# Issuing the activations and the small inputs from ScalarE's queue, and the weight slabs first from SyncE's

## The diff under test

The five transfers that stood at the head of SyncE's program (two halves of x, three small ones between them) and the row of gate biases are issued by ScalarE, ahead of its two tables; SyncE's first issue is the first slab. Nothing else differs.

```diff
         @block.sync
         def _(sp):
-            for n in range(2):
-                k = slice(n * KT // 2, (n + 1) * KT // 2)
-                sp.dma_start(u[:, k, :], x_t[:, k, :]).then_inc(x_in[n], 16)
-                if n == 0:
-                    sp.dma_start(first_rows, rows[:, 0:ROW_GATES]).then_inc(c_in, 16)
-                    sp.dma_start(lane[:, 0:L_IDENT], per_lane[:, 0:L_IDENT]).then_inc(lane_in, 16)
-                    sp.dma_start(mask_row, mask_a[:, 0:A_GROUP, :]).then_inc(mask_in, 16)
-            sp.dma_start(gate_rows, rows[:, ROW_GATES:]).then_inc(rows_in, 16)
             for at, (name, i, width, _) in enumerate(ORDER):
                 if at >= RING:
...
+            for n in range(2):
+                k = slice(n * KT // 2, (n + 1) * KT // 2)
+                act.dma_start(u[:, k, :], x_t[:, k, :]).then_inc(x_in[n], 16)
+                if n == 0:
+                    act.dma_start(first_rows, rows[:, 0:ROW_GATES]).then_inc(c_in, 16)
+                    act.dma_start(lane[:, 0:L_IDENT], per_lane[:, 0:L_IDENT]).then_inc(lane_in, 16)
+                    act.dma_start(mask_row, mask_a[:, 0:A_GROUP, :]).then_inc(mask_in, 16)
+            act.dma_start(gate_rows, rows[:, ROW_GATES:]).then_inc(rows_in, 16)
             act.dma_start(bucket[:], buckets).then_inc(bucket_in, 16)
             act.dma_start(krt[:], trig_mask).then_inc(tables_in, 16)
```

## The program it belongs to

```python
mod = jax.nn.silu(c) @ w_ada[l] + b_ada[l]
shift1, scale1, gate1, shift2, scale2, gate2 = jnp.split(mod[:, None, :], 6, axis=-1)
u = rms_norm(h, g_mix[l]) * (1.0 + scale1) + shift1
proj = u @ w_in[l]
qa, ka, va, q_lat, kv_lat, gpre_a, gpre_b = jnp.split(proj, IN_SPLITS, axis=-1)
y_a = sliding_window_gqa(qa, ka, va, ..., sinks_a[l], rel_bias) @ w_br_a[l]
y_b = latent_attention(q_lat, kv_lat, ...) @ w_br_b[l]
merged = jax.nn.sigmoid(gpre_a) * y_a + jax.nn.sigmoid(gpre_b) * y_b
h = h + gate1 * (merged @ w_out[l])
u = rms_norm(h, g_ffn[l]) * (1.0 + scale2) + shift2
f = (jax.nn.silu(u @ w_ffn_gate[l]) * (u @ w_ffn_up[l])) @ w_ffn_down[l]
h = h + gate2 * f
```

## Where the time went without the edit

| | |
|---|---|
| median of 3 runs | 264.2 us (263.87 to 265.02) |
| profiled execution: its own time | 264.34 us |
| span of its slowest core | 262.6 us (all cores 259.8 to 262.6) |
| TensorE busy | 198.1 us, 75% of the span |
| VectorE busy | 87.4 us, 33% |
| ScalarE busy | 53.7 us, 20% |
| moved by DMA | 85.57 MB, 326 GB/s over the span |
| share of DMA queue q1 (SyncE's) | 96.2% of the 16 engines' span |

### Profiler output for the unedited kernel

The page is one execution under the profiler, slowest core; times in us unless marked ns, Lnnn a source line. Parts: engine busy times, 40 slices in busy tenths (PEclk is TensorE's granted clock), DMA queues, the critical chain, the costliest instruction groups (busy, mean ns, idle before and its releaser), DMA issues.

```text
span 262.6 us, 2340 instructions; the slowest of 8 cores (259.8 to 262.6 us)
## 1 busy us (share of the span) xinstructions
PE 198.1 (75%) x907; PEld 77.3 (29%) x907; DVE 87.4 (33%) x190; ACT 53.7 (20%) x101; POOL 3.2 (1%) x16
## 2 busy tenths in 40 slices
PE   0799849899999899999347484895665766667665
PEld 0333414343234344565011121231111212212124
DVE  1159968530416658990341203110100020100004
ACT  1356422342652142220200004100000010100000
POOL 3000000000000000000000000000000000000000
PEclk9999997999999999999959998699999999999999
DMA  6999999999999999999999999999999999999982
GB/s 153 296 338 345 336 352 337 350 335 348 344 339 337 318 322 328 351 348 337 354 326 327 361 343 343 343 326 326 343 347 334 352 337 338 338 352 337 339 286 70
DMA packets 13535, 85.57 MB, mean 326 GB/s; under 512 B 1648, under 2 KB 2192, under 8 KB 4947
## 3 DMA queue, kind: packets, MB, share of 16 engines
q1 hardware_dynamic: 13254, 85.20, 96.2%
q10 hardware_dynamic: 270, 0.22, 0.3%
HBM read 85.16 MB, written 0.26 MB: 325 GB/s over the span
## 4 chain that ended last, share of the span: by engine, by line
DMA 59%; PE 30%; SPq 4%; DVE 3%; ACT 3%; issue 1%; ACTq 0%
PE bank L758 14%; DMA ring<-w_out 13%; DMA ring<-w_ada 12%; DMA ring<-w_ffn_up 12%; DMA ring<-w_down_end 11%; DMA ring<-w_down 11%; SPq L315 3%; PE bank L850 2%; PE bank L851 2%; PE bank L905 1%; PE bank L963 1%; PE bank L964 1%; PE bank L999 1%; DVE junk L553 1%; PE bank L827 1%
## 5 line engine op out<-in xcount | busy, mean ns | idle before, releaser
L758 PE MATMUL bank<-ring,u 128*64 128x512 f32 (+2 forms) x288 | 64.6, 569 | 19.8 <-DMA ring<-w_ffn_up 10.3
L553 DVE CUSTOM_DVE_ANT_0 junk<-ring,csilu,lane 128x1024 f32<-128x1024 f32 x32 | 41.0, 1283 | 16.6 <-DMA ring<-w_ada 16.1
L758 PEld LDWEIGHTS bank<-ring,u 128*64 128x64 f32 x288 | 23.4, 140 | 58.0 <-issue 18.9
L758 PE MATMUL bank<-ring,fT 128*64 128x512 f32 (+1 forms) x136 | 21.6, 450 | 10.0 <-DMA ring<-w_down 9.6
L735 DVE TENSOR_TENSOR sg<-sg,bank 128x512 f32<-128x512 f32 (+1 forms) x3 | 1.9, 644 | 51.9 <-ACT sg L530 51.9
L758 PE MATMUL bank<-ring,csb 128*64 128x512 f32 x64 | 15.5, 605 | 0.0
L758 PEld LDWEIGHTS bank<-ring,fT 128*64 128x64 f32 x136 | 8.0, 136 | 22.9 <-DMA ring<-w_down 11.8
L532 ACT ACTIVATE fT<-bank 128x512 f32<-128x512 f32 (+1 forms) x3 | 1.7, 563 | 63.6 <-PE bank L1057 63.6
L758 PE MATMUL bank<-ring,oAT 128*64 128x512 f32 x16 | 5.5, 823 | 7.4 <-DMA ring<-w_br 7.2
L765 PE MATMUL bank<-V,ones 1*128 1x512 f32 x4 | 3.7, 1089 | 7.9 <-DMA V<-in_rows 7.9
L395 ACT ACTIVATE u<-u,mod,gs 128x512 f32<-128x512 f32 x8 | 6.5, 814 | 14.7 <-DVE gs L560 14.7
(11 more groups left out here) (189 smaller groups left out, 191.0 us busy)
## 6 DMA issues: line engine op xcount, KB each, us to landing
ring<-w_ada SPq DMA_DIRECT2D x16, 1024.0 KB, 20.8
ring<-w_down SPq DMA_DIRECT2D x9, 1024.0 KB, 30.3
ring<-w_gate SPq DMA_DIRECT2D x8, 1024.0 KB, 26.1
ring<-w_ffn_gate SPq DMA_DIRECT2D x8, 1024.0 KB, 33.1
ring<-w_ffn_up SPq DMA_DIRECT2D x8, 1024.0 KB, 33.7
ring<-w_ga SPq DMA_DIRECT2D x4, 1024.0 KB, 17.7
ring<-w_gb SPq DMA_DIRECT2D x4, 1024.0 KB, 16.4
ring<-w_br SPq DMA_DIRECT2D x4, 1024.0 KB, 25.1
```

The costliest lines, as they stand in the source:

```text
L553: product = nc.vector.tensor_tensor_reduce(out=junk[:], in0=w[:, n * D:(n + 1) * D], in1=csilu[:], scale=1.0, scalar=bcol[:, b_at + at + k ...
L758: last = mm(dst[half * T:(half + 1) * T, 0:n], left, w[:, half * n:(half + 1) * n], start=start, stop=stop)
```

## Timing with the edit

The edit cost 1.3% of the run time.

The changed kernel takes 267.33 us (median of 4 runs, 266.74 to 268.06) against 264.03 us before (4 runs, 263.73 to 265.02). The ratio is 1.0126, 95% interval 1.0100 to 1.0151, so 3.3 us slower; 263.2 us was predicted.

The account below looks back on a forecast made before the run. The prediction took the stream of weights to bound the kernel. A 1.0 us gain at the start, with the later small inputs absorbed by the queue, gave 263.2 us, between 261.8 and 265.0, against 264.03 us measured before.

Parts of the forecast that it names:

- The kernel is bound by the stream of weights, and the end moves only if the stream starts better or runs dry: Whole kernel: DMA engines full from about 2 us on; the end moves only if bytes start sooner, faster, or run dry.
- 1.0 us gained at the start, of at most 2.5: Start of the stream, 2 to 14 us: slabs queued beside x save 1.0 us, somewhat under half the bound.
- the bound of 2.5 us: Start, to 14 us: 3.2 MB moved would take 9.4 us at 340 GB/s, so about 2.5 us could be saved.
- The bucket table lands near 16 us, and 1 to 2 us of delay reach TensorE: Start: table lands behind x, near 16 us; VectorE's slab reductions start some 3 us later, perhaps 1 to 2 reach TensorE.
- The idle time that the prediction leaned on: VectorE's reductions had idle time between them while the last modulation slab arrived, so only part of some 3 us reaches TensorE.
- No landing is shorter than 13.5 us, so the queue absorbs the delay: Slab queue: no slab took under 13.5 us from issue to landing, so the end should not see the delay.
- The strongest other way: Attention stage: x very late, ring-freeing reads slip over 10 us, stream runs dry, 266.5 us; no chance of its own given.
- the 0.10 given to any loss over 0.5%: Whole kernel: chance of slower by over 0.5% was 0.10, within 0.5% 0.54, faster by over 0.5% 0.36.

## Afterwards

### Why the prediction was wrong

The main cause of the 3.3 us: in the changed kernel (numbers of its slowest core) x, the row of c and the bucket table share the DMA engines with slabs from the start and land late (bucket table 25.0 us, 5.4 before; second half of x 21.9 us, 13.4 before). VectorE, which copies that table before anything else, starts its reductions at 28.2 us and not at 17.4; TensorE's attention stage comes 8.0 us later; and SyncE's wait for the buffer of `kv_up`, which is read last in that stage, ends at 89.3 us and not at 81.3. By about that time the queue of slabs is empty, and the DMA engines, which were busy all the time before, stand idle: their share in 88 to 90 us is 0.33 to 0.57 in every core, from 0.94 or more. Between 44 and 124 us the rate fell from 338.6 to 321.4 GB/s (mean of the 8 cores): 17.2 GB/s over 80 us are 1.38 MB, 4.1 us at the old rate, of which 3.3 us show in the time. Three runs carry the chain from late inputs to the hole. With the slabs held back until the first half of x had landed, all else as changed, the time was back at 1.0011 of the kernel before and the hole gone. With only the bucket table late in the old kernel the time was 1.0113 of it, with the hole. With the bucket table early and x later still (second half used at 29.6 us) it was 1.0126, with the hole.

Point by point:

- **The kernel is bound by the stream of weights, and the end moves only if the stream starts better or runs dry.** Right in the main: in each kernel that was slower by over 1% the rate of 44 to 124 us was 320 to 322 GB/s, against 338.6 before, and the changed kernel moved the same 85.57 MB. The rate is not the whole of the time, though: the old kernel with `kv_up` two places later in the stream had 323.1 GB/s there and was only 0.3% slower than the old one.
- **1.0 us gained at the start, of at most 2.5.** Too much. As the mean of the 8 cores the changed kernel had moved 3.51 MB by 14 us and the old one 3.41, so 0.10 MB or 0.3 us at 340 GB/s, and by 44 us next to nothing of it was left (0.02 MB). The old kernel's 3.2 MB, from which the bound of 2.5 us came, were those of one core.
- **The bucket table lands near 16 us, and 1 to 2 us of delay reach TensorE.** This is the step that failed: the table was used at 25.0 us, and VectorE's reductions started 10.8 us late, not 3. The working counted 2 MB of slabs beside 2 MB of x. The queues show that for the first 10 us only (packets, MB, share of the 16 engines; q1 is SyncE's, q10 ScalarE's; first 0 to 10 us of the changed kernel, then 10 to 20 us):

```profile
q1 hardware_dynamic: 141, 1.11, 43.6%
q10 hardware_dynamic: 134, 1.04, 32.7%
```

```profile
q1 hardware_dynamic: 304, 2.06, 66.3%
q10 hardware_dynamic: 304, 1.10, 33.5%
```

From 10 to 20 us both queues moved 304 packets, but SyncE's carried 2.06 MB in them and ScalarE's 1.10. By 20 us the 2.1 MB ahead of the table had only just gone through, beside 3.2 MB of slabs. The second half of x was used at 21.9 us, and the 25 KB table 3.2 us after it. The Trainium skill, *DMA: Bandwidth & Descriptors*, section "Queues, rings and completion order", says that each DMA engine goes round robin between its queues packet by packet; the equal counts agree with it, and in this stretch the split is one of packets and not of bytes. From 25.0 us on VectorE had no slack left: each slab takes it some 2.8 us, it had eight of them and 4.9 us of normalization, and so it ended at 55.3 us. The idle time that the prediction leaned on (VectorE waiting for slabs) was real but small: from the first reduction to the last modulation VectorE took 29.7 us before and 26.9 after, so it took up 2.8 us of the 10.8, and 8.0 us reached TensorE.
- **No landing is shorter than 13.5 us, so the queue absorbs the delay.** Its size was misread. What counts is the slack at one place, the wait for the buffer of `kv_up`, and a landing time has the transfer of the slab itself and the latency in it. That wait ended at 81.3 us. In the changed kernel the engines of the slowest core had work until about 89 us, and the first bytes come over 1 us after an issue (at the start: issue at 0.82 us, nothing moved by 2.0 us), so the wait had to end by some 87 to 88 us: about 6 us of slack in this core, an estimate from these rows. In the cores whose share fell in 86 to 88 us already (to 0.77 in the lowest) it was less. A delay of 1 to 2 us would have gone into it, one of 8.0 us did not. With the slabs held back until the first half of x had landed, SyncE's wait ended at 80.6 to 83.6 us and no hole opened.
- **The strongest other way: x very late, reads slip by over 10 us, the stream dry in the attention stage, 266.5 us.** This was the right mechanism, though the reads slipped by 8.0 us and not by over 10. It had no more than the 0.10 given to any loss over 0.5%, and the time came out 0.8 us above it.

What stays open: of the 4.1 us of lost transfer, 2.4 us are idle time of the engines (mean share in 44 to 124 us 0.97, from 1.00). The rest is a lower rate while the engines count as busy, mostly in 94 to 124 us, behind the first hole, and no run gives a cause for it. How the delay splits between the bucket table and x is known in part: with VectorE's copies moved behind the normalization of x, 3.1 of the 8.5 us of delay came back (means of the 8 cores) and the loss was 0.60% and not 1.26%. And a late chain may cost something beside the hole: with `kv_up` two places later in the stream the changed kernel and the old one had the same idle time (1.4 and 1.3 us), and the changed one was still 0.5% slower (1.0085 and 1.0032 of the old kernel as it was).

### What to carry to other kernels

When weights and first inputs come from two queues, work out when each small input lands by the packets queued on the other queue, and follow the latest one through the program order of the engine that waits for it: here a 25 KB table behind 2 MB set the start of everything. In a ring of buffers, read the slack where the issuer waits longest, and not from the shortest landing. In this kernel a full stream gained next to nothing from being started sooner, and lost when what must be computed first was pushed back: its buffers came free later, and the gap was paid in the middle.

The Trainium skill, *DMA: Bandwidth & Descriptors*, section "Rules for kernel authors", says that spreading transfers over several issuing engines saves only their issue time, as all run on the same 16 engines; the 0.3 us gained by 14 us here agrees.

### What the runs showed that was not expected

- Issuing x on ScalarE 1.1 us later (1.95 us and not 0.82), behind two tables of 155 KB, made its first half land 7 us later (17.9 and not 11.0 us). In the first 10 us ScalarE's queue then moved 0.24 MB beside SyncE's 1.84, where in the changed kernel it was 1.04 beside 1.11:

```profile
q1 hardware_dynamic: 241, 1.84, 67.5%
q10 hardware_dynamic: 128, 0.24, 9.5%
```

The packet counts of ScalarE's queue are nearly the same (128, and 134 in the changed kernel), so its packets were small ones. But SyncE's queue moved 241 packets beside them, so equal turns for the two queues, as in 10 to 20 us of the changed kernel, don't explain this stretch, and its cause isn't shown.
- Slabs issued 3.7 us later than before (first at 7.46 us, not 3.79) cost no more than 0.3% (ratio 1.0011, up to 1.0033). ScalarE's queue, with x and the small inputs, moved all of the 2.00 MB of the first 10 us, about as much as both queues before (2.04 MB).
- The 340 GB/s of the steady stream isn't the most that the DMA engines of one core move. In 90 to 92 us of the changed kernel, while core 4 moved 45 GB/s, cores 1, 3 and 5 moved 397 to 426 GB/s at a share of 0.94 to 1.06. Those same cores then ran thin at 102 to 104 us (share 0.52 to 0.70). What lets them run faster there, no run shows.
